# RWKV units without an engine's own waits, with the waits put at the readers

## The chip, the cores and the metric

One core of a Trainium2 chip runs the whole program. The metric is the device time of one execution in microseconds. Engines: TensorE (PE in the profile, PEld for its weight loads), VectorE (DVE), ScalarE (ACT), GpSimd (POOL) and SyncE (SP), each with its own queue of instructions, and 16 DMA engines. Engines tell each other of finished work through semaphores.

## The reference

One inference step of a one-layer decoder for a prompt of 512 tokens and 64 sample tokens (8 sequences of 8), width 1024:

```
cols = rmsnorm(x) @ w_in                       # float32
ml   = mLSTM(cols[:2056])                      # 4 heads of 128, matrix memory
rw   = RWKV-7(cols[2056:])                     # 8 heads of 64
x    = x + concat(ml, rw) @ w_out
x    = x + PEER(rmsnorm(x))                    # 16384 experts, top 16 of 8 heads
y    = rmsnorm(x)
```

The change lies in the RWKV-7 part. Its recurrence is, for each head and token,

```
sa = S @ (-kk)
S  = S * w + outer(sa, kk * a) + outer(v, k)
y  = S @ r
```

followed by a norm over each head, a bonus term and a gate. The outputs are the rows y and the new states of both mixers.

## The kernel before

The kernel is one block with an instruction stream written out by hand for each engine. It runs in this order: projections with w_in, four mLSTM heads, four RWKV units, the product with w_out, the routing of the experts, the expert stage (dense products with all experts, about three quarters of the time) and the final norm.

**Units.** The 8 RWKV heads are worked off in four units p = 0 to 3 of two heads (128 channels). The prompt is cut into chunks of 64 tokens; within a chunk the recurrence is solved in closed form, which needs the inverse of a unit triangular 64x64 matrix per chunk and head. A unit has four tiles d = 0 to 3 for the prompt, each in a PSUM bank of its own, and one for the sample tokens (names with S: GS, MS, XS, NVS, TSS). Each step goes from PE through PSUM to a copy, mask or sum on ACT or DVE and back to PE:

- ACT copies the transposed columns: tok4, tokS (lines 1035, 1039; semaphore tok_ready).
- DVE masks the Gram products: G4 (line 2347), GS (2353; gram_read), then M3 (line 2361), MS (2366; masked).
- ACT copies NV (line 1050), NVS (1054; nv_ready).
- Inverse steps s = 0 to 3: PE squares the matrix (stage_done), ACT copies the powers into XM or XS (lines 1062, 1070; powers_ready), and DVE adds the inverse so far (lines 2376 for s = 0, 2381 behind it, 2389 and 2393 for the sample; inverse_step).
- Merges m = 0, 1 join blocks of 16 to 32 and 32 to 64: ACT copies TB (line 1086; merge_b), DVE adds into XM (line 2418; merged).
- ACT copies TSS (line 1079) and TS (line 1101; ts_ready); DVE takes the results into reff, Gt and PH (lines 2449 to 2451).

**Beside a unit.** Each engine's stream calls step() at fixed places. It puts in a piece of the finishing of unit p-1 (post: the chunk states Sst at line 2298, the norm with its reciprocals at lines 2322 and 2324, the gate) and a piece of the preparation of unit p+1 (prep: decays, the norm of kk with its reciprocals at lines 2127 and 2129, rw_kk at 2131, the bonus sums of PE at lines 1418 and 1419). GpSimd computes most of the preparation of the next unit in its own stream; for unit 1 it starts when DVE has written the bonus of unit 0 (line 2111). In unit 0 the mLSTM's last head is finished beside the masks (head_scale, lines 2183 to 2185, and head_out, line 2192).

**Waits.** An engine starts instructions in order, but an instruction may start before the one in front has written its result. The kernel has two helpers that make the engine wait for its own instruction: link(), with a counter of the engine, and own(), with the semaphore that the instruction raises anyway for other engines:

```
def own(signal):
    raised[signal.name] = raised.get(signal.name, 0) + 1
    act.wait_ge(signal, raised[signal.name])
```

In the units nearly each copy, mask and sum is followed by own(), so the next instruction of that engine waits for it, whether it reads the result or not.

Of the kernel before, what the change touches and what calls it, by code (L numbers as in the profile page):

```python
# [67 lines left out]
def hybrid_step(nc, xT_d, x_d, par_d, small_d, conv0_d, shift0_d, cn0_d, s0_d, w_in, w2_d, a2_d, g2_d,  # L68
# [11 lines left out]
    with ctx:  # L80
# [718 lines left out]
        def _(act):  # L799
# [230 lines left out]
            for p in range(4):  # L1030
                step, rest = beside(p, prep, post)
                y = XP[p % 2]["y"]
                for t in PROMPT:
                    act.wait_ge(S("tok_done"), 5 * p + t + 1)
                    act.activation(tok4[:, t, :, :], bank[t][:, :].rearrange("p (a d) -> p a d", a=4), ACT.Copy
                                   ).then_inc(S("tok_ready"), 1)
                    own(S("tok_ready"))
                act.wait_ge(S("tok_done"), 5 * p + 5)
                act.activation(tokS[:, :, :], bank[5][:, 256:512].rearrange("p (a d) -> p a d", a=4), ACT.Copy
                               ).then_inc(S("tok_ready"), 1)  # L1040
                own(S("tok_ready"))
                if p == 0:
                    head_std(3)
                    head_rows(3)
                else:
                    step()
                    step()
                for d in range(4):
                    act.wait_ge(S("nv_done"), 5 * p + d + 1)
                    act.activation(NV[d][:, :, :], bank[d][:, 128:256].rearrange("p (s d) -> p s d", s=2), ACT.Copy  # L1050
                                   ).then_inc(S("nv_ready"), 1)
                    own(S("nv_ready"))
                act.wait_ge(S("nv_done"), 5 * p + 5)
                act.activation(NVS[:, :], bank[5][:, 128:192], ACT.Copy).then_inc(S("nv_ready"), 1)
                own(S("nv_ready"))
                if p:
                    step()
                    step()
                for s in range(4):
                    for d in range(4 if s < 3 else 0):  # L1060
                        act.wait_ge(S("stage_done"), stage_no(p, s, d))
                        act.activation(XM[d][s % 2][:, :, 0:2, :],
                                       bank[d][:, 0:384].rearrange("p (s a d) -> p s a d", s=2, a=3)[:, :, 0:2, :],
                                       ACT.Copy).then_inc(S("powers_ready"), 1)
                        own(S("powers_ready"))
                        if d == 1:
                            step()
                    if s < 2:
                        act.wait_ge(S("stage_done"), stage_no(p, s, 4))
                        act.activation(XS[s][:, 0:2, :], bank[5][:, 0:128].rearrange("p (a d) -> p a d", a=2), ACT.Copy  # L1070
                                       ).then_inc(S("powers_ready"), 1)
                        own(S("powers_ready"))
                    if p == 0:
                        step()
                    step()
                    if s == 3:
                        step()
                act.wait_ge(S("ts_done"), 5 * p + 1)
                act.activation(TSS[:, :, :].rearrange("p a d -> p (a d)"), bank[5][:, 0:128], ACT.Copy).then_inc(S("ts_ready"), 1)
                own(S("ts_ready"))  # L1080
                step()
                for m in range(2):
                    for d in range(4):
                        c_mg += 1
                        act.wait_ge(S("merge_a"), c_mg)
                        act.activation(TB[d][:, :, :, :].rearrange("p s a d -> p (s a d)"), bank[d][:, 0:256],
                                       ACT.Copy).then_inc(S("merge_b"), 1)
                        own(S("merge_b"))
                        if d == 1:
                            step()  # L1090
                    step()
                    if m == 0:
                        act.wait_ge(S("sample_done"), 3 * p + 1)
                        if p >= 2:
                            act.wait_ge(S("mix_ready"), 3 + p)
                        act.activation(y[:, SEQ:NT], bank[5][:, 64:128], ACT.Copy).then_inc(S("y0_ready"), 1)
                        own(S("y0_ready"))
                        step()
                for d in range(4):
                    act.wait_ge(S("ts_done"), 5 * p + d + 2)  # L1100
                    act.activation(TS[d][:, :, :, :].rearrange("p s a d -> p (s a d)"), bank[d][:, 0:256], ACT.Copy
                                   ).then_inc(S("ts_ready"), 1)
                    own(S("ts_ready"))
                step()
                for tp in range(2):
                    act.wait_ge(S("gh_done"), 2 * p + 1 + tp)
                    yv = y[:, 256 * tp:256 * tp + 256].rearrange("p (s c j) -> p s c j", s=2, c=2)
                    for c in range(2):
                        ins = act.activation(yv[:, :, c, :], bank[2 * tp + c][:, :].rearrange(
                            "p (s a j) -> p s a j", s=2, a=4)[:, :, 1, :], ACT.Copy)  # L1110
                    ins.then_inc(S("y0_ready"), 1)
                    own(S("y0_ready"))
                step()
                step()
                rest()
# [870 lines left out]
        def _(dve):  # L1986
# [354 lines left out]
            for p in range(4):  # L2341
# [3 lines left out]
                for d in range(4):  # L2345
                    dve.wait_ge(S("gram_done"), 3 * p + d // 2 + 1)
                    TT(G4[d][:, :, :, :], bank[d][:, :].rearrange("p (s a j) -> p s a j", s=2, a=4),
                       mask4[:, :, :].unsqueeze(1).to_broadcast([128, 2, 4, 64]), ALU.mult).then_inc(S("gram_read"), 1)
                    own(S("gram_read"))
                    if p == 0 and d == 1:  # L2350
                        head_scale(3)
                dve.wait_ge(S("gram_done"), 3 * p + 3)
                TT(GS[:, :, :], bank[5][:, 0:256].rearrange("p (a j) -> p a j", a=4), mask4s[:, :, :], ALU.mult
                   ).then_inc(S("gram_read"), 1)
                own(S("gram_read"))
                if p:
                    step()
                    step()
                for d in range(4):
# [1 line left out]
                    TT(M3[d][:, :, :, :], bank[d][:, 0:128].rearrange("p (s j) -> p s j", s=2).unsqueeze(2)  # L2361
                       .to_broadcast([128, 2, 3, 64]), mask3[:, :, :].unsqueeze(1).to_broadcast([128, 2, 3, 64]),
                       ALU.mult).then_inc(S("masked"), 1)
                    own(S("masked"))
                dve.wait_ge(S("m_done"), 3 * p + 3)
                TT(MS[:, :], bank[5][:, 0:64], masks[:, :], ALU.mult).then_inc(S("masked"), 1)
                own(S("masked"))
                if p == 0:
                    head_out(3)
                else:  # L2370
# [2 lines left out]
                for s in range(4):  # L2373
                    for d in range(4):
                        if s == 0:
                            TT(XM[d][0][:, :, 2, :], G4[d][:, :, 0, :], id64[:, :].unsqueeze(1).to_broadcast([128, 2, 64]),
                               ALU.add).then_inc(S("inverse_step"), 1)
                        else:
                            dve.wait_ge(S("stage_done"), stage_no(p, s, d))
                            dve.wait_ge(S("powers_ready"), power_no(p, min(s, 2), d))  # L2380
                            TT(XM[d][s % 2][:, :, 2, :],
                               bank[d][:, 0:384].rearrange("p (s a j) -> p s a j", s=2, a=3)[:, :, 2, :],
                               XM[d][(s - 1) % 2][:, :, 2, :], ALU.add).then_inc(S("inverse_step"), 1)
                        own(S("inverse_step"))
                        if d == 1:
                            step()
                    if s < 3:
                        if s == 0:
                            TT(XS[0][:, 2, :], GS[:, 0, :], id64[:, :], ALU.add).then_inc(S("inverse_step"), 1)
                        else:  # L2390
                            dve.wait_ge(S("stage_done"), stage_no(p, s, 4))
                            dve.wait_ge(S("powers_ready"), power_no(p, 1, 4))
                            TT(XS[s % 2][:, 2, :], bank[5][:, 128:192], XS[(s - 1) % 2][:, 2, :], ALU.add
                               ).then_inc(S("inverse_step"), 1)
                        own(S("inverse_step"))
                    if p == 0 and s == 0:
                        bonus(0)
                        tails()
# [11 lines left out]
                for m in range(2):  # L2410
                    for d in range(4):
# [4 lines left out]
                        else:  # L2416
                            dve.wait_ge(S("merged"), c_md - 4)
                        TT(XM[d][m % 2][:, :, 2, :], bank[d][:, 0:128].rearrange("p (s j) -> p s j", s=2),
                           XM[d][(3 + m) % 2][:, :, 2, :], ALU.add).then_inc(S("merged"), 1)
                        own(S("merged"))  # L2420
                        if d == 1:
                            step()
                    step()
# [454 lines left out]
```

## Time and profile before

| | |
|---|---|
| median of 3 runs | 2149.78 us (2147.59 to 2151.89) |
| profiled execution | 2149.1 us, its span 2147.2 us |
| PE busy | 2026.5 us, 94% of the span |
| DVE busy | 1539.2 us, 72% |
| ACT busy | 773.0 us, 36% |
| POOL busy | 646.6 us, 30% |
| granted TensorE clock, mean | 0.976 |

The span goes from the first to the last instruction of the program; the time of an execution is a little longer. Busy time is the union of an engine's instructions. Waits, register and semaphore instructions are not busy time. PE's ends are modelled. In the chain of work that ended last, "issue" is time between a release and the start that it lets go, and a name with q (DVEq) is an instruction of the engine's sequencer, such as a wait.

### The profile page before, as it was taken

The numbers are of one execution on the slowest core, as the hardware profiler recorded it, in microseconds if no ns is written. First come the engines' busy times: TensorE is split into PE (matmuls) and PEld (weight loads), VectorE is DVE, ScalarE is ACT, GpSimd is POOL, SyncE is SP. The second block draws the span as 40 slices with busy tenths as digits, with TensorE's granted clock in tenths as the row PEclk, the third lists the DMA queues.
The fourth block names the chain that finished last, engine by engine and source line by source line (L and its number), as shares of the span: only waits on it lengthen the run. The fifth ranks groups of instructions, "written<-read, shape, count | busy, mean of one in ns | idle before, by whom it ended". The sixth has DMA issues, their size and how long they took to land.

```text
span 2147.2 us, 36324 instructions
## 1 busy us (share of the span) xinstructions
PE 2026.5 (94%) x14769; PEld 1804.5 (84%) x14769; DVE 1539.2 (72%) x2671; ACT 773.0 (36%) x957; POOL 646.6 (30%) x531
## 2 busy tenths in 40 slices
PE   7999987878989898999999999999999999999997
PEld 7997876666449788989898888989999999999997
DVE  6526665676247899788998888897767666776676
ACT  5324443443023122344444544554322222222223
POOL 8144537450004200122332241122333223322330
PEclk9999989899999999999999999999999999999999
DMA  5112210011141214677887797679998888888873
GB/s 191 60 53 61 61 38 2 8 54 40 51 152 40 80 62 167 223 263 257 306 325 262 267 350 273 249 286 354 396 345 301 309 320 310 304 306 316 317 270 122
DMA packets 175774, 437.50 MB, mean 204 GB/s; under 512 B 12192, under 2 KB 92832, under 8 KB 165280
## 3 DMA queue, kind: packets, MB, share of 16 engines
q1 hardware_dynamic: 127552, 242.81, 32.3%
q0 software_dynamic: 36864, 134.23, 16.8%
q10 hardware_dynamic: 11232, 58.73, 6.7%
q8 instruction: 85, 1.39, 0.3%
q14 instruction: 41, 0.34, 0.0%
HBM read 368.57 MB, written 67.17 MB: 203 GB/s over the span
## 4 chain that ended last, share of the span: by engine, by line
PE 63%; DVE 16%; issue 2%; DMA 2%; ACT 2%; POOL 2%; ACTq 0%; DVEq 0%; POOLq 0%
PE bank L1958 29%; PE bank L1873 20%; PE bank L1781 3%; PE bank L1882 3%; DMA sca<-in_pu_rows,pick 2%; DVE u_lo L2523 2%; DVE sc L2516 2%; DVE si L2515 1%; DVE si L2518 1%; DVE sv L2517 1%; DVE sv L2514 1%; DVE sca L2529 1%; PE bank L1829 1%; PE bank L1507 1%; PE bank L1418 1%
## 5 line engine op out<-in xcount | busy, mean ns | idle before, releaser
L1873 PE MATMUL bank<-xhi,u_hi 128*128 128x448 f32 x1008 | 379.7, 377 | 6.9 <-DVE u_lo L2523 6.9
L1958 PE MATMUL bank<-w_hi,v_hi 128*128 128x448 f32 x1024 | 374.2, 365 | 0.8 <-ACT actb L1188 0.8
L1958 PE MATMUL bank<-w_hi,v_lo 128*128 128x448 f32 x1024 | 374.0, 365 | 0.0
L1958 PE MATMUL bank<-w_lo,v_hi 128*128 128x448 f32 x1024 | 374.0, 365 | 0.0
L1873 PE MATMUL bank<-xhi,u_lo 128*128 128x448 f32 x1008 | 369.4, 366 | 0.0
L1873 PE MATMUL bank<-xlo,u_hi 128*128 128x448 f32 x1008 | 368.6, 366 | 0.0
L785 POOL DMA_INDIRECT sca<-in_pu_rows,pick x128 | 172.0, 1344 | 573.4 <-DVE sdot L2529 444.9
L785 POOL DMA_INDIRECT rows_v<-in_pv,pick x128 | 194.7, 1521 | 424.3 <-DVE xs L2736 373.0
L1241 ACT ACTIVATE v_hi<-v_raw 128x4096 fp32r<-128x4096 f32 x32 | 116.1, 3627 | 425.9 <-PE bank L1958 397.9
L2760 DVE TENSOR_TENSOR v_lo<-v_raw,v_hi 128x4096 fp32r<-128x4096 f32 x32 | 141.6, 4425 | 163.1 <-ACT v_hi L1241 163.1
L1873 PEld LDWEIGHTS bank<-xhi,u_hi 128*128 128x128 f32 x1008 | 189.6, 188 | 21.1 <-issue 6.7
L1958 PEld LDWEIGHTS bank<-w_hi,v_hi 128*128 128x128 f32 x1024 | 192.3, 188 | 16.3 <-ACT actb L1188 1.1
L1958 PEld LDWEIGHTS bank<-w_hi,v_lo 128*128 128x128 f32 x1024 | 192.3, 188 | 15.3
L1958 PEld LDWEIGHTS bank<-w_lo,v_hi 128*128 128x128 f32 x1024 | 192.3, 188 | 15.2
L1873 PEld LDWEIGHTS bank<-xhi,u_lo 128*128 128x128 f32 x1008 | 190.3, 189 | 17.4
L1873 PEld LDWEIGHTS bank<-xlo,u_hi 128*128 128x128 f32 x1008 | 190.2, 189 | 15.0
L1188 ACT ACTIVATE actb<-bank 128x448 f32<-128x448 f32 x128 | 69.7, 545 | 338.8 <-PE bank L1873 331.3
L2523 DVE TENSOR_TENSOR u_lo<-u_raw,u_hi 128x2048 fp32r<-128x2048 f32 x64 | 146.5, 2290 | 54.9 <-ACT u_hi L1160 54.3
L2736 DVE SCALAR_TENSOR_TENSOR xs<-rows_v,sdot,xs 128x1024 f32<-128x1024 f32 x127 | 162.8, 1282 | 14.5 <-DMA rows_v<-in_pv,pick 7.7
L2529 DVE CUSTOM_DVE_ANT_0 sca<-sca,xs 128x1024 f32<-128x1024 f32 x128 | 151.8, 1221 | 16.2 <-DMA sca<-in_pu_rows,pick 14.5
L1209 ACT ACTIVATE gst<-bank 128x512 f32<-128x512 f32 x112 | 125.3, 1147 | 17.6 <-PE bank L1882 15.1
L1160 ACT ACTIVATE u_hi<-u_raw 128x2048 fp32r<-128x2048 f32 x64 | 123.4, 1928 | 18.8 <-ACT gst L1209 7.7
(657 smaller groups left out, 3614.1 us busy)
## 6 DMA issues: line engine op xcount, KB each, us to landing
u_raw<-in_pu SPq DMA_DIRECT2D x64, 1024.0 KB
v_raw<-in_pv SPq DMA_DIRECT2D x32, 2048.0 KB, 16.9
act_scratch<-actb ACTq DMA_DIRECT2D x64, 448.0 KB
gate_scratch<-gst ACTq DMA_DIRECT2D x14, 2048.0 KB, 8.7
wts<-act_scratch SPq DMA_DIRECT2D x32, 896.0 KB, 4.7
gring<-gate_scratch SPq DMA_DIRECT2D x32, 896.0 KB, 8.6
wring<-in_w_q SPq DMA_DIRECT2D x4, 2048.0 KB, 8.8
wp_raw<-in_w_in SPq DMA_DIRECT2D x7, 1024.0 KB, 6.5
```

Of the source, the lines that this page charges most:

```text
L785: pool.indirect_dma_start(dst, None, rows[:, :], bass.IndirectOffsetOnAxis(pick[:, s:s + 1], 0)).then_inc(s_row[s % RING], 16)
L1160: act.activation(u_hi[:, g % 2, :, :], u_raw[:, g % 2, :, :], ACT.Copy).then_inc(S("u_hi_ready"), 1)
L1188: act.activation(actb[:, q, e, :], bank[b][:, 0:DS], ACT.Gelu).then_inc(S("dot_banks_free"), 1)
L1209: act.activation(gst[:, c % 2, :, o:o + 4].rearrange("p a t -> p t a"), bank[5 + k % 2][:, :].rearrange("p (t a) -> p t a", t=4), ACT.Copy ...
L1241: act.activation(v_hi[g % 2][:, :], v_raw[g % 2][:, :], ACT.Copy).then_inc(S("v_hi_ready"), 1)
L1781: return mm(bank[jj % 6][0:n, :], mixT[:, kt, t0:t0 + n], w_o[:, half, kt, :], start=kt == 0, stop=kt == KD - 1)
L1873: ins = mm(bank[b][:, 0:DS], lhsT, rhs[:, 0:DS], **on)
L1958: ins = mm(bank[c][:, 0:DS], lhsT, rhs[q][:, e, :], **on)
L2523: TT(u_lo[:, g % 2, :, :], u_raw[:, g % 2, :, :], u_hi[:, g % 2, :, :].bitcast(f32), ALU.subtract).then_inc(S(f"u_lo_ready{g % 2}"), 1)
L2529: dve.tensor_tensor_reduce(rows_u[s % RING], rows_u[s % RING], xs[:, :], 1.0, 0.0, ALU.mult, ALU.add, sdot[:, s:s + 1]).then_inc(S("row_us ...
L2736: STT(out=accS[:, :], in0=rows_v[:, s % RING, :], scalar=sdot[:, s:s + 1], in1=accS[:, :], op0=ALU.mult, op1=ALU.add).then_inc(S("row_adde ...
L2760: TT(v_lo[q][:, :], v_raw[q][:, :], v_hi[q][:, :].bitcast(f32), ALU.subtract).then_inc(S("v_lo_ready"), 1)
```

## The change

The calls of own() behind the tok4, tokS, NV, NVS, XM, XS, TSS, TB and TS copies of ACT and behind the G4, GS, M3, MS, XM and XS operations of DVE, the merges among them, are taken out. Where DVE itself reads what it wrote, a wait is put in front of the reader: for gram_read before the first inverse step reads G4 or GS, and for the inverse_step of the stage before in the later ones. The merges have such waits already. The other own() and link() calls of these streams, those inside step() among them, stay. No arithmetic, order or transfer is changed.

```diff
@@ scalar: tok4, tokS
                                    ).then_inc(S("tok_ready"), 1)
-                    own(S("tok_ready"))
                 act.wait_ge(S("tok_done"), 5 * p + 5)
...
-                own(S("tok_ready"))
...
@@ scalar: NV, NVS
-                    own(S("nv_ready"))
...
-                own(S("nv_ready"))
...
@@ scalar: powers
                                        ACT.Copy).then_inc(S("powers_ready"), 1)
-                        own(S("powers_ready"))
                         if d == 1:
                             step()
...
-                        own(S("powers_ready"))
...
@@ scalar: TSS, TB, TS
-                own(S("ts_ready"))
...
-                        own(S("merge_b"))
...
-                    own(S("ts_ready"))
...
@@ vector: masks
                        mask4[:, :, :].unsqueeze(1).to_broadcast([128, 2, 4, 64]), ALU.mult).then_inc(S("gram_read"), 1)
-                    own(S("gram_read"))
                     if p == 0 and d == 1:
                         head_scale(3)
...
-                own(S("gram_read"))
...
-                    own(S("masked"))
...
-                own(S("masked"))
...
@@ vector: inverse steps
                         if s == 0:
+                            dve.wait_ge(S("gram_read"), 5 * p + d + 1)
                             TT(XM[d][0][:, :, 2, :], G4[d][:, :, 0, :], id64[:, :].unsqueeze(1).to_broadcast([128, 2, 64]),
                                ALU.add).then_inc(S("inverse_step"), 1)
                         else:
                             dve.wait_ge(S("stage_done"), stage_no(p, s, d))
                             dve.wait_ge(S("powers_ready"), power_no(p, min(s, 2), d))
+                            dve.wait_ge(S("inverse_step"), stage_no(p, s - 1, d))
                             TT(XM[d][s % 2][:, :, 2, :],
...
-                        own(S("inverse_step"))
                         if d == 1:
                             step()
                     if s < 3:
                         if s == 0:
+                            dve.wait_ge(S("gram_read"), 5 * p + 5)
                             TT(XS[0][:, 2, :], GS[:, 0, :], id64[:, :], ALU.add).then_inc(S("inverse_step"), 1)
                         else:
                             dve.wait_ge(S("stage_done"), stage_no(p, s, 4))
                             dve.wait_ge(S("powers_ready"), power_no(p, 1, 4))
+                            dve.wait_ge(S("inverse_step"), stage_no(p, s - 1, 4))
...
-                        own(S("inverse_step"))
...
@@ vector: merges
                            XM[d][(3 + m) % 2][:, :, 2, :], ALU.add).then_inc(S("merged"), 1)
-                        own(S("merged"))
                         if d == 1:
                             step()
```

## Rows read from the trace of the kernel before

**Rows 1.** Stretches: busy us of PE, PEld, DVE, ACT, POOL; clock, DMA, GB/s.

```profile
304.00:364.90 60.90, 46.55 (x926) 39.34 (x926) 37.03 (x93) 25.66 (x60) 32.50 (x26) 0.86 0.02 7
364.90:431.00 66.10, 53.63 (x1048) 43.33 (x1049) 44.20 (x86) 26.42 (x59) 31.94 (x26) 0.87 0.02 7
431.00:495.30 64.30, 51.10 (x1048) 41.87 (x1048) 44.69 (x86) 26.42 (x59) 31.69 (x26) 0.92 0.20 72
495.30:546.90 51.60, 43.34 (x1037) 36.80 (x1037) 31.99 (x76) 17.57 (x48) 0.00 (x0) 0.97 0.03 9
546.90:2147.20 1600.30, 1554.89 (x8788) 1385.73 (x8788) 1221.82 (x2024) 549.17 (x494) 405.05 (x273) 0.99 0.69 254
```

**Rows 2.** Groups by line: count, busy us, mean ns of one, idle before.

```profile
L2361 DVE TENSOR_TENSOR M<-bank,mask 128x384 f32<-128x384 f32 x16 | 8.9, 557 | 0.6
...
L1062 ACT ACTIVATE XM<-bank 128x256 f32<-128x256 f32 x48 | 18.4, 383 | 21.2 <-PE bank L1645 13.4 <-PE bank L1638 6.9
L1109 ACT ACTIVATE rw_y<-bank 128x128 f32<-128x128 f32 x8 | 1.8, 275 | 11.5 <-PE bank L1772 11.5
```

**Rows 3.** Timeline of DVE, p=1: start, length, line, count, idle before.

```profile
373.94 2.33 DVE L2361 TENSOR_TENSOR M<-bank,mask 128x384 f32<-128x384 f32 x4
```

**Rows 4.** Timeline of DVE, end of p=0.

```profile
361.44 0.29 DVE L2449 TENSOR_TENSOR rw_reff<-bank,rw_AR 128x128 f32<-128x128 f32 x1 [1.31 <-ACT rw_y L1109]
361.64 0.28 DVE L2450 TENSOR_TENSOR Gt<-bank,id 128x128 f32<-128x128 f32 x1
```

**Rows 5.** Timeline of DVE, p=1, between the merges.

```profile
413.99 1.95 DVE L2322 RECIPROCAL rw_d<-rw_d 128x288 f32<-128x288 f32 x1
415.86 0.16 DVE L2427 TENSOR_TENSOR cn<-bank,cn 128x64 f32<-128x64 f32 x1
```

**Rows 6.** Timeline of ACT, p=1, second inverse step.

```profile
392.20 0.80 ACT L1062 ACTIVATE XM<-bank 128x256 f32<-128x256 f32 x2
```

**Rows 7.** Timeline of ACT, end of p=0.

```profile
362.97 0.45 ACT L1109 ACTIVATE rw_y<-bank 128x128 f32<-128x128 f32 x2 [1.66 <-PE bank L1772]
```

**Rows 8.** Chain that ended last, p=0 from the masks: start, us, what.

```profile
308.37 0.70 DVE G L2347
...
314.25 0.95 DVE mixT L2192 x2
...
318.66 1.04 POOL rw_k L705
```

**Rows 9.** The same chain behind POOL's stretch.

```profile
352.54 1.13 PE bank L1418 x2
```

**Rows 10.** The same chain, p=1: masks, then the inverse steps.

```profile
376.33 0.45 PE bank L1609 x8
...
393.45 0.24 DVE XS L2393
...
396.16 0.30 DVE XM L2381
...
401.88 0.64 DVE rw_y L2309
```

**Rows 11.** Timeline of DVE, p=2, behind the Gram masks.

```profile
440.82 0.69 DVE L2291 TENSOR_TENSOR SsS<-bank,EpE 128x512 f32<-128x512 f32 x1 [0.95 <-PE bank L1521]
```

**Rows 12.** The chain, p=1: the merges.

```profile
412.70 0.89 PE bank L1705 x16
...
413.67 0.30 DVE XM L2418
```

**Rows 13.** The chain, p=3: first inverse step.

```profile
511.31 0.30 DVE XM L2376
```

**Rows 14.** The chain, p=0: a wait by itself.

```profile
307.58 0.02 DVEq L2346
```

**Rows 15.** The chain, p=1 and p=2: the same two products.

```profile
381.40 2.07 PE bank L1418 x2
...
444.64 1.05 PE bank L1418 x2
```

## Prediction

> **What bounds the kernel now.** I read the stretches first, then the chain of work that ended last, then the timelines of VectorE (DVE) and ScalarE (ACT) along that chain. The four RWKV units, where the whole change lies, take 60.9, 66.1, 64.3 and 51.6 us of the 2147.2 us span [rows 1]; behind them come 1600 us of the expert stage, in which TensorE (PE) is busy 1555 us. So the stage in question is 11% of the span, and nothing behind it is touched. That expert stage starts from the output of the mixers (its loads and products wait for mix_ready and what follows it), so what the units save reaches the end one for one.
>
> Inside the units no engine is full: PE 76% to 84%, DVE 61% to 70%, ACT 34% to 42% (busy over length [rows 1]). They are bound by a chain that goes round PE, ACT and DVE, and in unit p=0 by GpSimd (POOL). The chain shows stretches in which one DVE instruction follows the other, each behind a small hole; these are the places that the change can shorten. Idle time elsewhere in DVE or ACT ends with a PE release and will stay.
>
> **What a removed wait is worth.** With the wait, four M masks of 557 ns each [rows 2] take 2.33 us [rows 3]: (2.33 − 4 × 0.557) / 3 = 0.034 us of hole between two. Without such a wait, the trace has DVE instructions of the same kind, PSUM in, 128x128, 0.29 us long, that start at 361.44 and 361.64 [rows 4]: 0.20 apart, so the next starts some 0.085 before the last one has ended. A removed wait between two ready instructions is thus worth 0.034 + 0.085 = 0.119 us on DVE. Waits for other engines that are already satisfied don't spoil this: the copy at line 2427 has two of them and starts at 415.86, 0.08 before the reciprocal in front of it ends (413.99 + 1.95) [rows 5]. For ACT: two XM copies of 383 ns with the wait take 0.80 [rows 2, 6], a hole of 0.034; two copies of 275 ns without it take 0.45 [rows 2, 7], an overlap of 0.10; together 0.134 us.
>
> The Trainium skill speaks against this: "VectorE: DVE Perf Modes", section "The DRAIN you can't avoid", says that the pipe is flushed after each operation and that chaining without semaphores saves nothing (8 copies, 13.88 us either way). By that rule the sum below would be zero; this trace disagrees (0.20 between the starts of instructions of 0.29 us [rows 4]).
>
> **The sum, unit by unit.** The change drops 37 own waits per unit on each of the two engines, 296 in all. Only those count where the next instruction is otherwise ready and stands on the chain.
>
> p=0: on the chain from the G masks to the mixT product (308.37 to 314.25 [rows 8]) ten own waits go: G to G, G to head_scale, G to G, G to GS, GS to M, M to M three times, M to MS, MS to mixT. The three inside head_scale and the one behind it stay. 10 × 0.119 = 1.19 us, and POOL's preparation of unit 1 starts that much before 318.66. From there POOL is the chain until 352.54 [rows 8, 9]: everything that DVE and ACT save in those 34 us is hidden by POOL, and PE will wait for it at line 1418 longer.
>
> p=1 (and p=2, whose chain repeats it 65 us later). Masks: SsS keeps its wait, so the first M gains nothing; the three others 3 × 0.119 = 0.36, and PE's line 1609 stands right behind them [rows 10]. The G masks and NV copies save nothing: SsS stands behind them and waits for PE, with DVE idle for 0.95 us before it in p=2 [rows 11]; PE is bound by the gate product. First inverse step behind the square root: ACT XM to XM 0.13, then DVE XM to XS and XS to Sst 2 × 0.119 = 0.24 [rows 10]. From 396.16 to rw_y at 401.88 [rows 10] seven: XM to XM, XM to Sst, XM to XM, XM to XS, XS to rw_kk, XM to XM, XM to rw_y = 0.83 (Sst, SsS, the second reciprocal and rw_kk keep theirs). Merges: from 413.67 [rows 12] to mixT five: XM to reciprocal, XM to XM, XM to rw_y, XM to XM, XM to mixT = 0.60. The second TB copy saves nothing, as PE is still at the first half of its 0.89 us of line 1705 [rows 12] when it arrives. Sum 0.36 + 0.13 + 0.24 + 0.83 + 0.60 = 2.16 us, twice: 4.32.
>
> p=3: there is no preparation beside it. Masks 0.36; XM to XM, XM to XS, XS to bX 0.36 [rows 13]; merges 0.60: 1.32 us.
>
> Total 1.19 + 4.32 + 1.32 = 6.8 us, from 55 waits on DVE and 2 on ACT; the other 239 are covered by PE or POOL.
>
> **What is added.** DVE gets 19 reader waits per unit (gram_read before the first inverse step, inverse_step of the stage before for the later ones). All of them ask for something that DVE itself finished at least four instructions earlier, and PE has read it since. They stand where an own wait stood, and a sequencer wait takes 0.02 [rows 14]; behind a late one the next XM would queue, and PE's next stage for it, but none is late. I take 0; the other bound is 76 × 0.02 = 1.5 us if none were covered. No DMA, no queue order and no step of the neighbouring units moves.
>
> The profiled execution took 2149.1 us (span 2147.2, 1.9 around it): 2149.1 − 6.8 = 2142.3. The median of the runs is 0.7 above it, so I forecast 2143.0 for the median. Changes under 0.2% (4.3 us) can't be told from none here, as the runs themselves lie 4.3 us apart.
>
> **Rivals.**
>
> 1. As summed: 2143.0. Its own range: if a tenth of the pairs turn out to be held by PE, −6; if the unit-0 front and the hidden pairs gain a little from earlier PE releases, −8; the runs' spread adds 2 on either side: 2139.5 to 2146. Chance 0.66.
>
> 2. The change doesn't do what it says: the instructions still don't overlap, because the one in front empties first, and only the hole of 0.034 goes, 57 × 0.034 = 1.9 us, 2147.9; or the hole stays too, 2149.8. For it: the holes behind a wait are equal everywhere, so the end of the instruction in front may count by itself. Against it: the pairs of [rows 4, 5, 7]. Chance 0.12. The section "The DRAIN you can't avoid" of the Trainium skill's page "VectorE: DVE Perf Modes" describes this case, with the second of the two times.
>
> 3. TensorE's clock. It stood at the lower level, 1.2 GHz, for part of each unit: a mean of 0.87 in p=1 means 26% of 66.1 us, 0.92 in p=2 16% of 64.3 [rows 1]; the same two products of line 1418 took 2.07 at the lower level and 1.05 at the higher [rows 15]. Over the four units that is 48 us. The two twin units differ by 6.9 us at the lower level and 1.8 us in time: 0.26 us lost for each. Shorter holes between PE's work should keep it at 2.4 GHz for more of the time: half of the 48 us back is another 6 us, 2137. Chance 0.09. A shift the wrong way may eat the gain: at 0.26 each, 10 to 26 us more at the lower level leave nothing that can be told, 2147 to 2149.8. Chance 0.09.
>
> 4. Slower: the same clock, further. The break-even is 26 us more at the lower level. If p=2 and p=3, now at 0.92 and 0.97, fell to 0.75 each, that would be 45 us more, +11.6 − 6.8 = +4.8: 2154.6. For it: PE has the lowest occupation just where DVE runs alone, and it fell there in p=1 and p=2. Against it: these holes become shorter, not longer. Chance 0.04.
>
> **How the numbers follow.** Faster by over 0.2%: 0.66 × 0.95 + 0.09 = 0.72. Within 0.2%: the other 0.03 of the likeliest, 0.12 of rival 2 and 0.08 of the clock's worse half, 0.23. Slower: 0.05. The range of 8 in 10 reaches on the fast side to 2138 (most of rival 3's better half) and on the slow side to 2149, which takes in rival 2's 1.9 us with the spread of the runs, and most of the clock's worse half; rival 4 stays outside. The likeliest one's own range is 2139.5 to 2146.
>
> **What would show it.** Right: four M in a row take 0.557 + 3 × 0.472 = 1.97 instead of 2.33, four G some 2.51 instead of 2.87, two ACT XM copies 0.67 instead of 0.80; the XM pairs of the merges start 0.21 apart instead of 0.33; POOL's rw_k of unit 0 starts 1.2 us earlier and its 34 us are as before; the four units last 59.7, 63.9, 62.1 and 50.3 us at equal clocks, and the 1600 us behind them don't change. Wrong: starts still 0.59 apart (rival 2); units whose length follows the granted clock instead (rivals 3 and 4); or a PE or ACT release that now ends last in front of the second M, Sst or mixT, which would mean that I counted pairs that another engine held anyway.

## The result and the profile after

| | before | after |
|---|---|---|
| median of six runs each | 2148.45 us | 2131.56 us |
| range | 2144.86 to 2151.89 | 2124.24 to 2134.06 |
| profiled execution (span) | 2149.1 (2147.2) | 2132.74 (2130.8) |

The ratio is 0.9916, 95% interval 0.9898 to 0.9934: 17 us faster, where the sum gave 6.8 and a median of 2143.0. The sign is right, the size is 2.5 times what the sum gave, and 2131.56 lies outside the range of 2138 to 2149.

The stretches of the kernel after (the four units and the rest; us, busy time and count by engine, PEclk, DMA share, GB/s), to be held against [rows 1]:

```profile
305.64:363.69 58.05, 43.34 (x927) 36.96 (x926) 35.03 (x93) 24.41 (x60) 32.07 (x26) 0.91 0.02 4
363.69:420.86 57.17, 48.49 (x1049) 39.82 (x1049) 42.11 (x86) 25.13 (x59) 32.43 (x26) 0.94 0.02 8
420.86:478.51 57.65, 48.80 (x1048) 40.17 (x1049) 42.01 (x86) 25.12 (x59) 32.42 (x26) 0.94 0.22 81
478.51:529.49 50.98, 44.55 (x1037) 38.49 (x1037) 29.43 (x76) 17.19 (x48) 0.00 (x0) 0.93 0.03 9
529.49:2130.79 1601.30, 1556.93 (x8788) 1387.06 (x8788) 1221.51 (x2024) 549.19 (x494) 401.21 (x273) 0.99 0.69 254
```

The whole gain lies in the units: 2.9, 8.9, 6.7 and 0.6 us less, against a forecast of 1.2, 2.2, 2.2 and 1.3. What stands ahead of them and behind them is 1.6 and 1.0 us longer, which is the scatter between runs: in e5 and e15, the same kernel run again, the units start at 306.22 and 304.38. The two twin units, p=1 and p=2, which have the same work and the same chain, give far more than was counted.

The instructions themselves did what was forecast. DVE of p=1 (start, length, count), where [rows 3] stood at 2.33 for the four M:

```profile
367.29 2.48 DVE L2338 TENSOR_TENSOR G<-bank,mask 128x512 f32<-128x512 f32 x4 [3.71 <-PE bank L1571]
...
372.58 1.95 DVE L2350 TENSOR_TENSOR M<-bank,mask 128x384 f32<-128x384 f32 x4
...
408.43 0.49 DVE L2407 TENSOR_TENSOR XM<-bank,XM 128x128 f32<-128x128 f32 x2
408.83 0.81 DVE L2317 SCALAR_TENSOR_TENSOR rw_y<-rw_y,par,rw_d 128x576 f32<-128x576 f32 x1
```

Four M (the masked Gram products) take 1.95 (forecast 1.97), four G 2.48 (2.51), two merge XM 0.49, so that they start 0.20 apart (0.21), and rw_y starts 0.09 before the second of them ends (408.92).

What was not foreseen stands in ACT's timeline. In front of a square root or a sigmoid that follows copies, the trace shows an instruction ACT_TABLE_LOAD of 1.28 us, the load of that function's table. The kernel before, p=1, at the square root for the group variance:

```profile
407.64 0.38 ACT L1086 ACTIVATE TB<-bank 128x256 f32<-128x256 f32 x1 [0.47 <-PE bank L1696]
410.05 1.28 ACT L1022 ACT_TABLE_LOAD   x1 [2.02 <-PE bank L1508]
411.34 0.69 ACT L1022 ACTIVATE rw_d<-bank,eps_t 128x512 f32<-128x512 f32 x1
```

The chain of before at the same place:

```profile
410.00 0.02 ACTq L1021
...
410.16 1.18 issue
411.34 0.69 ACT rw_d L1022
```

ACT of the kernel after, same place:

```profile
399.74 0.38 ACT L1079 ACTIVATE TB<-bank 128x256 f32<-128x256 f32 x1 [0.47 <-PE bank L1687]
400.14 1.28 ACT L1022 ACT_TABLE_LOAD   x1
402.05 0.69 ACT L1022 ACTIVATE rw_d<-bank,eps_t 128x512 f32<-128x512 f32 x1 [0.62 <-PE bank L1499]
```

Before, the load of the square root's table waits 2.02 us for PE's variance product (line 1508) and only then takes its 1.28 us; the chain passes through it, as "issue". After, it runs straight behind the TB copy, while PE still works, and rw_d starts 0.03 behind the end of PE's product. The chain of after:

```profile
401.90 0.12 PE bank L1499
402.02 0.02 issue
402.05 0.02 ACT rw_d L1022
```

The same holds for the sigmoid of line 882 behind NVS. Before:

```profile
379.15 1.28 ACT L882 ACT_TABLE_LOAD   x1 [1.74 <-PE bank L1419]
```

After:

```profile
375.49 1.28 ACT L882 ACT_TABLE_LOAD   x1
```

What differs in the program is the own wait of the copy in front. With the own wait there, PE's wait (line 1021) is an instruction of ACT's queue by itself, the ACTq of the chain, ahead of the load; without it no such piece is left, PE's release ends rw_d's own idle time, and the load goes ahead of it.

Two theories came out of this. A: the removed waits of ScalarE freed the table loads, some 5 us. B: TensorE's clock; the units spent 47.8 us at 1.2 GHz in the profile of before and 30.7 in that of after. The rivals are the prediction's own sum, in which only pairs count (two instructions of one engine, one behind the other, with a wait removed between them) and were mis-sized, and luck with the six runs (C).

### The profile page after: what moved, and what is told of

The parts are those of the page before. It is cut to its first block, busy times and chain, and to the rows that moved or that the text cites. A ratio compares the mean times of both kernels' runs of the same rounds, so it can differ in the third digit from the quotient of the medians.

```text
span 2130.8 us, 36139 instructions
## 1 busy us (share of the span) xinstructions
PE 2020.3 (95%) x14769; PEld 1802.1 (85%) x14769; DVE 1529.5 (72%) x2671; ACT 768.8 (36%) x957; POOL 643.2 (30%) x531
## 4 chain that ended last, share of the span: by engine, by line
PE 65%; DVE 15%; issue 2%; ACT 2%; POOL 2%; DMA 1%; ACTq 0%; DVEq 0%; POOLq 0%
PE bank L1949 29%; PE bank L1864 22%; PE bank L1772 3%; PE bank L1873 3%; DVE sc L2504 2%; DVE u_lo L2511 1%; DMA sca<-in_pu_rows,pick 1%; DVE si L2503 1%; DVE si L2506 1%; DVE sv L2502 1%; DVE sv L2505 1%; DVE sca L2517 1%; PE bank L1820 1%; PE bank L1498 1%; DVE isel L2646 1%
## 5 line engine op out<-in xcount | busy, mean ns | idle before, releaser
L785 POOL DMA_INDIRECT rows_v<-in_pv,pick x128 | 189.7, 1482 | 429.4 <-DVE xs L2724 379.3
```

Of the source, the lines that this page charges most:

```text
L785: pool.indirect_dma_start(dst, None, rows[:, :], bass.IndirectOffsetOnAxis(pick[:, s:s + 1], 0)).then_inc(s_row[s % RING], 16)
```

## Experiments

Every ratio is that to the kernel before, timed on the same chip at the same time. Before came to a median of 2149.43 over 86 such runs.

### The halves (e1, e2)

e1 takes only ACT's lines of the diff, e2 only DVE's.

> Only ScalarE's own waits are gone; VectorE keeps all of its own. By the prediction on record this half is worth 0.26 us (two XM pairs), so no change can be told (2148). Theory A (table loads): an ACT own wait in front of an operation that needs another table and waits for PE makes the 1.28 us table load stay behind the PE wait; without it the load runs early. Behind the products of lines 1508 and 1419 this gives 1.3 us each in units 1 and 2, the first of them on the chain: 3 to 5 us faster, 2143.5 to 2145.5, and the unit lengths of 1 and 2 fall by 1.3 to 2.6 us at equal clocks. Theory B (clock alone): no gain of its own, the time follows the us at 1.2 GHz in the four units, 47.8 in the kernel before.

> Only VectorE's own waits are gone (with the 19 reader waits per unit added); ScalarE keeps its own. By the prediction on record: 6.5 us faster, 2142. Theory A (table loads): the same 6.5, and the loads at lines 882 and 1022 still start after PE's release, the rest of the 17 us is missing. Theory B (clock): most of the 17 us comes here, 2132 to 2136, with 30 us instead of 48 at 1.2 GHz in the four units.

ACT's half: 2145.14, ratio 0.9974 (0.995 to 0.9997). DVE's half: 2143.11, 0.9954 (0.9926 to 0.9982). The ACT half, counted at 0.26 us, brings 4 to 6 (the interval reaches from 0.6 to 11), as A says; in DVE's half the two loads still start behind PE (p=1: 380.99 and 408.43, after 0.90 and 2.49 us of waiting). Neither half has the 17 us, and B's version, nearly all of it from DVE, is out. By the medians the halves bring 4.3 and 6.3 of the 17.7 us, so 7 us came only with both together, with intervals that reach 5 to 6 us to either side.

### The two waits ahead of the table loads (e3, e4)

e3 is the whole change with two waits of ACT back in each unit; e4 is the kernel before without the same two.

```diff
                 act.activation(NVS[:, :], bank[5][:, 128:192], ACT.Copy).then_inc(S("nv_ready"), 1)
+                act.wait_ge(S("nv_ready"), 5 * p + 5)
...
                                        ACT.Copy).then_inc(S("merge_b"), 1)
+                        if m == 0 and d == 1:
+                            act.wait_ge(S("merge_b"), c_mg)
```

> The whole change, with two of ScalarE's own waits per unit put back: the one behind NVS (ahead of the first lora sigmoid) and the one behind the second TB copy of the first merge level (ahead of the square root for the group variance). Theory A (table loads): the loads at these two lines start after PE's release again, and units 1 and 2 are 1.3 us longer each by the square root and up to 1.3 by the sigmoid: 2134 to 2137, against 2131.6 with the whole change. Theory B (clock alone) and the prediction on record: 2131.6 to 2132, a difference of 0.1 per wait at most.

> The kernel before, with only the same two own waits of ScalarE per unit taken out and everything else kept. Theory A (table loads): the loads of the sigmoid and of the square root run 1.3 us ahead of PE's release, units 1 and 2 are 1.3 to 2.6 us shorter each: 2143 to 2146. Theory B and the prediction on record: no change that can be told, 2148.

Measured: e3 2137.69, 0.9932 (0.9906 to 0.9958), 0.7 above what A gave; e4 2143.42, 0.9967 (0.9948 to 0.9986), as A says. ACT of e3 at the square root of p=1:

```profile
398.46 0.85 ACT L1080 ACTIVATE TB<-bank 128x256 f32<-128x256 f32 x2 [0.36 <-PE bank L1690]
401.58 1.28 ACT L1022 ACT_TABLE_LOAD   x1 [2.27 <-PE bank L1502]
402.88 0.69 ACT L1022 ACTIVATE rw_d<-bank,eps_t 128x512 f32<-128x512 f32 x1
```

The same of e4:

```profile
405.80 0.38 ACT L1086 ACTIVATE TB<-bank 128x256 f32<-128x256 f32 x1 [0.22 <-PE bank L1699]
406.20 1.28 ACT L1022 ACT_TABLE_LOAD   x1
408.24 0.69 ACT L1022 ACTIVATE rw_d<-bank,eps_t 128x512 f32<-128x512 f32 x1 [0.76 <-PE bank L1511]
```

One wait on ACT's own copy moves the load by some 2 us, to the other side of PE's release. It does so in the twins of all seventeen profiles: where the own wait stands the load starts behind PE's release, and where it is gone the load starts 0.02 behind the copy. The Trainium skill, "ScalarE: Activation LUTs", section "What ACT_TABLE_LOAD costs", puts a switch at 1283 ns and a drain of about 1380 ns more; here the load takes 1.28 and the next ACTIVATE starts 0.01 behind it, so the drain isn't seen.

Since the clock differs from run to run, the sizes are read from DVE's starts in p=1 or p=2, in stretches at 2.4 GHz (us; XM and M are DVE's operations of those names, mixT is the second operation of line 2111 in the kernel before). The stretch with * is at 1.2 GHz for 2 to 4 us in the units used, which changes it little there: the whole change took 8.56 with none of it and 8.57 with 3.4, both in e15. The 8.77 of before is from e6, below:

| from ... to | before | e4 | e3 | whole | pairs on record |
|---|---|---|---|---|---|
| first M to first XM | 5.01 | 5.01 | 4.60 | 4.61 | 0.36 |
| to XM of the third step | 13.30 | 12.40 | 12.84 | 11.76 | 0.37 |
| to XM of the fourth step | 5.32 | 5.32 | 4.68 | 4.68 | 0.60 |
| to the first merge * | 8.77 | 8.76 | 8.55 | 8.57 | 0.24 |
| to the second merge level | 7.60 | 6.26 | 7.28 | 5.94 | 0.36 |
| to mixT | 7.95 | 7.95 | 7.43 | 7.44 | 0.24 |
| sum | 47.95 | 45.70 | 45.38 | 43.00 | 2.16 |

The loads alone are worth 2.25 (before to e4) or 2.38 (e3 to whole) in each twin unit, 1.34 of it at the square root; the own waits 2.57 (before to e3) or 2.70 (e4 to whole), where 2.16 were on record. The two add up, so neither hides the other. In p=0 POOL's stretch hides the one load that waits for PE, and p=3 loads no table, so A is worth 4.6 us.

### The own waits of the merges (e9)

```diff
                            XM[d][(3 + m) % 2][:, :, 2, :], ALU.add).then_inc(S("merged"), 1)
+                        own(S("merged"))
```

> The whole change, with VectorE's own wait put back behind each addition of the merges alone. Read from the profile, at 2.4 GHz throughout: from the first merge addition to mixT units 1 and 2 took 13.38 us with the whole change (5.94 + 7.44). By the prediction on record five pairs count, 0.60: 13.98. By the difference between the kernel with early loads (6.26 + 7.95 = 14.21) and the whole change seven count: 13.38 + 7 x 0.119 = 14.21. If the own wait has no price by itself and the gain came with the loads and the clock: 13.38. Whole kernel: 2 to 3 us above the whole change.

One run, 2130.22, which can't be told from the whole change. It doesn't show the 2 to 3 us that were expected of the whole kernel; the price is read from the stretches. In p=2 the two last took 6.17 and 7.95 = 14.12 (whole change 13.38), in p=3, to the mixT of line 2330 (before's number), 6.17 and 3.01 against 5.94 and 2.51: 0.73 to 0.74, six pairs at 0.12. In p=1 the first merge itself came 1.6 us later (10.18 behind the fourth step, below), so its stretches can't be used. DVE of p=2:

```profile
468.29 0.62 DVE L2407 TENSOR_TENSOR XM<-bank,XM 128x128 f32<-128x128 f32 x2
468.94 0.82 DVE L2317 SCALAR_TENSOR_TENSOR cn<-cn,par,rw_d 128x576 f32<-128x576 f32 x1
```

From the first XM to the instruction behind the second 0.65, against 0.40 above (408.43 to 408.83): 0.25 for two waits. The price of a wait stands, and the rival that it has none by itself is out.

### The mask waits and the clock (e10, e12, e13), the inverse steps' (e14), the whole again (e5, e15)

e10 and e12 are one kernel, the whole change with own(S("gram_read")) and own(S("masked")) back behind the G and M masks; e13 is the kernel before without these alone (and with the reader waits on gram_read); e14 is the whole change with the waits of the inverse steps back:

```diff
                                XM[d][(s - 1) % 2][:, :, 2, :], ALU.add).then_inc(S("inverse_step"), 1)
+                        own(S("inverse_step"))
...
                                ).then_inc(S("inverse_step"), 1)
+                        own(S("inverse_step"))
```

> The whole change, with VectorE's own waits put back behind the G and M masks alone. From the first M mask to the first inverse step units 1 and 2 took 4.61 us with the whole change; by the prediction on record three pairs of M masks count and the G masks nothing: 4.61 + 0.36 = 4.97, and the stretch from the unit's start to the first M mask stays at 8.90. In unit 0, where ten pairs stand on the chain, the time from its start to the first inverse step goes from 9.94 (6.99 + 2.95) to 11.13. If PE's product behind each mask is the bound: no change in units 1 and 2.

> The whole change with VectorE's own waits back behind the G and M masks, as before but timed. By the pairs alone 1.3 us in unit 0, 0.4 in each of the others: 2.5 us above the whole change, 2134, granted clock 0.980. If the holes at the masks decide over the clock: granted clock 0.975, low stretches at the first products of units 1 and 2 (XM0 to XM8 some 4.7 us longer in each), 2139 to 2143.

> The kernel before, without VectorE's own waits behind the G and M masks alone (five reader waits per unit added). By the pairs: 2.5 us, 2147, granted clock 0.976. If the holes at the masks decide over the clock: granted clock 0.980, 15 us less at 1.2 GHz, 2138 to 2143.

> The whole change with VectorE's own waits back behind the inverse steps alone. By the pairs (0.65 + 0.25 in units 1 and 2, more where the load of the root is not the bound, some 0.9 in unit 3): 3 us above the whole change, 2134 to 2135. If the masks decide over the clock, it stays at 0.980 here; if any hole on VectorE counts, it falls to 0.976 and the time rises to 2138 to 2141.

> The whole change once more, nothing else. Theory A+B (table loads 4.7 us, own waits 7 to 8 us, the rest the clock, which the shorter holes keep up): the mean granted clock of the runs stays near 0.981, 23 us less at 1.2 GHz than before, and the time near 2131.6, 0.8% below before. Theory C (the clock of the first six runs was luck): the granted clock falls back to the 0.976 of the kernel before, and the time to 2136 to 2138, 12 us below before.

> The whole change a third time, on the chip of the other three. 2131 to 2133, granted clock 0.980 to 0.982, if the clock's share belongs to the change; 2136 or more at 0.977 if it was chance.

A granted clock of 1.00 is 2.4 GHz and 0.50 is 1.2 GHz, so the us at 1.2 GHz are 2 x (1 − mean clock) x span, here over a whole run:

| kernel | runs | median us | ratio (95%) | mean clock | us at 1.2 GHz |
|---|---|---|---|---|---|
| before | 86 | 2149.43 | 1 | 0.9757 | 104 |
| whole change, after, e5 and e15 | 18 | 2131.75 | 0.9916; 0.9916 (0.9895 to 0.9938); 0.9906 (0.9885 to 0.9928) | 0.9806 | 83 |
| mask waits back, e12 | 12 | 2147.05 | 0.9984 (0.9963 to 1.0004) | 0.9743 | 111 |
| masks alone, e13 | 12 | 2145.43 | 0.9985 (0.9961 to 1.0008) | 0.9778 | 95 |
| inverse waits back, e14 | 6 | 2135.22 | 0.9929 (0.9909 to 0.9948) | 0.9800 | 85 |

C falls: three times six runs agree (2131.56, 2133.55 and 2131.64). The mask waits cost 15.4 us when put back (2147.05 against 2131.64 beside it; the higher of the two forecasts ended at 2143), where their pairs account for 2.5: 1.28 in p=0, which e12 lost again as forecast (first XM 11.22 behind the unit's start, whole change 9.95), and 0.40 in each of the others. The inverse steps' waits, which have more pairs on the chain of the twins, cost 3.6 (3 were forecast; the intervals of e14 and e15 overlap) and leave the clock alone. e10, a single run at 2157.7, was also longer behind the units, so e12 is used.

Most of what the pairs don't explain stands between the first M mask and the third inverse step of the twins: in e12 21.40 us in p=1 and 21.46 in p=2, in the whole change 16.37 and 16.36. The window of that stretch in p=1, kernel before:

```profile
373.94:395.90 21.96, 19.70 (x288) 15.48 (x288) 13.19 (x27) 12.51 (x27) 13.59 (x12) 0.77 0.01 2
```

The kernel after:

```profile
372.58:388.95 16.37, 14.95 (x288) 12.31 (x288) 13.17 (x28) 11.28 (x26) 14.38 (x12) 1.00 0.01 2
```

e12:

```profile
375.00:396.40 21.40, 19.61 (x288) 15.60 (x288) 12.54 (x27) 12.18 (x27) 13.41 (x12) 0.76 0.01 2
```

e14:

```profile
374.10:390.85 16.75, 15.17 (x288) 12.27 (x288) 13.54 (x28) 11.59 (x27) 12.98 (x11) 1.00 0.01 2
```

The same 288 products, 5 us apart, and the clock at 0.77 and 0.76 against 1.00. The timeline of PE in e12, from the NV product behind the masks on:

```profile
375.61 2.22 PE L1600 MATMUL bank<-tok,G 64*64 64x64 f32 x32 [0.86 <-DVE M L2352]
...
378.19 2.07 PE L1409 MATMUL bank<-xwa,w 64*128 64x512 f32 x2
...
380.78 0.42 PE L1626 MATMUL bank<-M,G 64*64 64x64 f32 x4
```

The same of the kernel after:

```profile
373.19 1.84 PE L1600 MATMUL bank<-tok,G 64*64 64x64 f32 x32 [0.86 <-DVE M L2350]
...
375.20 1.12 PE L1409 MATMUL bank<-xwa,w 64*128 64x512 f32 x2
...
376.58 0.28 PE L1626 MATMUL bank<-M,G 64*64 64x64 f32 x4
```

With the mask waits the 32 NV products are spread over 2.22 us instead of 1.84, and the products behind them run at the lower level: in e12 the granted clock is 1.00 from 375.00 to 377.77 and 0.50 from there to 388.01. PE is busy in all of those 10.24 us, so the lower level is paid almost in full. Such a low stretch at these products appeared in 7 of the 12 twin units of the six profiles with mask waits (before, e1, e4, e6, e10, e12), and in 2 of 22 without (eleven profiles; both of the 2 are in e11, below). So the wider spread makes it likelier and doesn't decide it. Taking the mask waits out by themselves (e13) removed it from both twin units of its profile, but 3.4 us at 1.2 GHz then stood ahead of the first M mask in both, which came 10.55 us behind the unit's start (8.90 with the whole change). Over its runs the us at 1.2 GHz fell by 9 and not by 22, and the time by 4 us, between the two forecasts and with an interval that includes none; the rest of the clock's gain needed other waits gone too. Which of them, isn't told apart.

### Keeping TensorE busy while it waits (e6, e7, e11), and more waits away (e8)

```diff
+            def keep(n):
+                for _ in range(n):
+                    mm(bank[4][:, 0:128], ident[:, :], ident[:, :], start=True, stop=True)
...
+                if p:
+                    pe.wait_ge(S("bonus_ready"), p + 1)
+                    keep(8)
                 pe.wait_ge(S("chan_ready"), p + 1)
```

and keep(3) before the gate_out wait, keep(5) before the y_full wait. e6 is this on the kernel before, e7 and e11 on the whole change (one kernel, run twice).

> The kernel before, and in units 1 to 3 TensorE multiplies the identity by itself into an unused bank where it would only wait: 8 products of 128 columns at the start of the unit, 3 in front of the gate wait, 5 in front of the wait for y_full (some 0.12 us each at 2.4 GHz). The output is unchanged. Theory B (clock): fewer us at 1.2 GHz in units 1 to 3 (30.7 before), at 0.24 to 0.46 us each: 10 to 20 us less give 3 to 8 us, 2142 to 2146. Rival (the clock doesn't follow what TensorE does in these holes, or the added products are late): as before or up to 3 us slower, 2149 to 2153.

> The whole change, with the same added products in units 1 to 3. Theory B (clock): of the 20.4 us at 1.2 GHz in units 1 to 3 half or more goes, 3 to 6 us: 2126 to 2129. Rival: 2131.6 to 2135.

> The whole change with the added products of the identity in units 1 to 3, once more, to see whether the first four runs (2128.2, granted clock 0.984) hold. Theory B (clock): 2127 to 2129, 14 to 16 us less at 1.2 GHz than with the whole change alone, 3 to 4 us faster than it. Rival (few runs): 2131 to 2134 like the whole change.

e6: 2146.31, 0.9992 (0.9975 to 1.0009), clock 0.9789. e7: 2128.2, 0.9896 (0.988 to 0.9912), clock 0.9842, but e11: 2137.11, 0.9922 (0.9895 to 0.9949), clock 0.9825. e11 lies above both of its forecasts. So the us at 1.2 GHz fell by 14 (e6), 16 (e7) and 8 (e11), and no gain in time can be told: e6's interval includes none, and the two medians of one kernel, e7 and e11, lie on either side of the whole change. e6's profile still has 10.2 us of it at the first products of p=1, and e11's in both twins. (A product with the identity shows as two matmuls 0.11 us apart, so it takes 0.22 us and not the 0.12 expected.) The two profiles of one kernel give the price on back-to-back products. Windows of p=1 in e7, the whole unit and the stretch from the masks to the third step:

```profile
362.50:419.29 56.79, 51.45 (x1080) 42.91 (x1081) 42.25 (x86) 25.14 (x59) 32.44 (x26) 0.97 0.03 8
371.31:387.67 16.36, 14.89 (x288) 12.31 (x288) 13.30 (x27) 11.20 (x26) 14.46 (x13) 1.00 0.01 2
```

The same in e11:

```profile
367.60:429.10 61.50, 54.97 (x1081) 44.96 (x1081) 41.80 (x86) 25.23 (x59) 32.07 (x26) 0.92 0.02 7
376.42:397.48 21.06, 19.64 (x288) 15.47 (x288) 12.87 (x28) 12.13 (x27) 14.10 (x12) 0.76 0.01 2
```

0.24 x 2 x 21.06 = 10.1 us at 1.2 GHz cost 4.7: 0.47 for each. Between the fourth step and the first merge the price depends on the place. The window of that stretch in e15, p=2, and PE's variance product in it:

```profile
451.17:459.75 8.58, 6.84 (x96) 5.52 (x96) 7.69 (x14) 2.77 (x5) 8.30 (x6) 0.80 0.01 4
457.97 1.12 PE L1498 MATMUL bank<-cn,blk 128*128 128x512 f32 x2 [0.41 <-DVE cn L2307]
```

The same in e9, p=1, whose added waits stand behind this stretch:

```profile
394.51:404.69 10.18, 7.05 (x96) 4.96 (x96) 7.67 (x14) 3.34 (x7) 9.54 (x6) 0.84 0.01 3
401.29 2.00 PE L1498 MATMUL bank<-rw_reff,blk 128*128 128x512 f32 x2 [1.77 <-DVE rw_reff L2307]
```

Both have 3.3 to 3.4 us at 1.2 GHz. In e15 (453.43 to 456.84) they end before the variance product and cost 0.01 us (8.57 against 8.56 with none); in e9 (401.40 on) they fall on it and on the merge's products, for which ACT and DVE wait, and cost 1.6. With 6.3 to 6.8 us of it the stretch took 8.86 (after, p=1) to 9.57 (e10, p=1). So one us at 1.2 GHz cost between nothing and 0.5 us, and the mean clock doesn't show which.

e8 takes the own waits out of the pieces beside the units as well (behind SsS, Sst, the decay difference, y, the square and mixT).

> The whole change, and VectorE also without the own waits inside the pieces that run beside the units: behind SsS, behind each Sst, behind the decay difference, y, the square and mixT (one reader wait added before the second SsS). By 0.119 us for each that stands on the chain (SsS to M, Sst to rw_sw twice, Sst to the reciprocal, Sst to SsS, SsS to the reciprocal, rw_sw to XM: seven in units 1 and 2, some three in unit 3): 2.0 us, 2129.5. If PE is the bound behind these instructions: 2131.6. If the shorter holes bring more of the clock back: below 2128.

2133.25, 0.994 (0.9918 to 0.9961), clock 0.9785, above all three forecasts, though its interval overlaps that of the whole change. The pairs came (p=1: 4.41 us against 4.61 at the masks, 4.43 against 4.68 in the third step, 7.31 against 7.44 at mixT), but both twin units now had 3.4 us at 1.2 GHz ahead of the first M mask and reached it after 10.37 us instead of 8.90. No kernel tried is shown to beat the whole change.

## Why the prediction was right in sign and wrong in size

- **What bounds the kernel**: right for the stage. The gain lies in the units alone and passes to the end. The sentence that idle time of DVE and ACT which ends with a PE release will stay is wrong for ACT: see the step that failed.
- **A removed wait is worth 0.119 us**: right, in all the forms that were named, by the timelines and by e9. So the rival that nothing overlaps is out: instructions of 0.28 us start 0.20 apart. That is against the rule of the Trainium skill that stood beside it ("VectorE: DVE Perf Modes", section "The DRAIN you can't avoid"), that chaining without semaphores saves nothing; the same section also says that an operation which isn't held starts earlier, and with that the traces agree.
- **The sum of the pairs**: mis-sized. At one clock, p=0 gave 1.28 (forecast 1.19; POOL's stretch behind it takes 33.4 us, 33.9 before, and hides the rest), the twins 2.6 to 2.7 each (2.16), p=3 2.05 (1.32; from the first M to mixT 31.08 before and 29.03 after, put together from stretches at 2.4 GHz): 8.6 instead of 6.8. The merges have six pairs, not five.
- **"The other 239 are covered by PE or POOL"**: the step that failed. Two of these waits in each twin unit were covered as waits, but each kept a table load of 1.28 us behind PE. The term stood at 0; e3 and e4 measured 2.25 to 2.38 us in each twin, 4.6 in all. The row was there: 2.02 us of idle time in front of a load that needs nothing from PE, and 1.18 "issue" on the chain.
- **The clock as a rival of 0.09 at 0.26 us for each us**: it belonged in the sum. 17.7 (2149.43 to 2131.75) − 8.6 − 4.6 leaves 4.5 us, which go with 22 us less at 1.2 GHz. This is a remainder and not a measurement: the interval of six runs of the whole change is 8 to 9 us wide. Nor do the terms explain each kernel. By them e12 would take 2149.43 − 6.1 − 4.6 = 2138.7 at the clock of before; it took 2147.05 (interval from 2141.5) with only 7 us more at 1.2 GHz, more than one us of time for each. The price of 0.26 came from whole units; on back-to-back products it is 0.47, between the fourth step and the first merge 0 to 0.5 by the place. That the mask waits bring the low stretch back is shown by e10 and e12, in all four of their twin units; why the clock falls at just these products in some units and executions is not.
- **Added reader waits at 0**: not tested by themselves, but nothing speaks against it; XM pairs of the third step, which carry the reader waits, start 0.21 apart (392.31 and 392.52).

## What to carry to other kernels

Before a wait is costed at nothing, look at what the hardware or the compiler puts between it and the instruction: a table load behind a wait that it doesn't need is visible as idle time ahead of the load, and an explicit wait on the engine's own last result can be what holds it there. Cost each stretch at one granted clock, from twin stretches of one kernel, and price the clock separately by where its low stretch falls. Where the granted clock differs from run to run, several profiles of one kernel tell more than one profile each of several kernels.

## Not expected of the hardware

- A table load ran ahead of an ACTIVATE's only wait (load at 400.14, release at 402.02, kernel after) and behind the first of two (load at 410.05, release at 409.98, kernel before).
- One kernel, two profiles: a stretch of 288 products took 16.36 us at a clock of 1.00 and 21.06 at 0.76 (e7, e11). Elsewhere in the unit the same 3.4 us at 1.2 GHz cost 0.01 us in one place and 1.6 in another (e15, e9).
- 0.4 us more between 32 products at the masks went with 28 us more at 1.2 GHz in the run (e12 against the whole change), and filling TensorE's waits with products took 14 us of it away (e6) without making the kernel measurably faster.
